# Last stage of a decoder layer: a buffer for every tile, GpSimd left out, two of four expert rows summed on TensorE

## The diff under test

Each tile gets a buffer of its own for its four rows, so the loads are issued at the start without waiting, tile by tile, and each tile has semaphores of its own. ScalarE makes ten diagonal matrices (`pick`), two for each tile, with the gates of the third and fourth chosen rows on the diagonal. TensorE multiplies those two rows by them into the banks that hold gates times `b2`; VectorE adds only the first two rows itself. Gain and shift go from GpSimd to VectorE, which does them for tile c - 1 in the middle of the norm of tile c.

```diff
-        self.arena = self.sb(ctx, "combine_arena", [128, 6 * SLOT])
+        self.arena = self.sb(ctx, "combine_arena", [128, 8 * SLOT])
...
         def _(sp):
-            sp.dma_start(x1[:, 0:NC, :], x1d[0:TP].rearrange("(c p) d -> p c d", p=128)).then_inc(s_ld, 16)
-            sp.dma_start(x1[0:TS, NC, :], x1d[TP:T]).then_inc(s_ld, 16)
-            sp.dma_start(b2, t["moe_b2"][0]).then_inc(s_ld, 16)
-            sp.dma_start(lng, t["ln2_g"][0].partition_broadcast(128)).then_inc(s_ld, 16)
-            sp.dma_start(lnb, t["ln2_b"][0].partition_broadcast(128)).then_inc(s_ld, 16)
-            for c in range(2):
-                load_rows(sp, c)
+            sp.dma_start(b2, t["moe_b2"][0]).then_inc(s_b2, 16)
             for c, (a, R) in enumerate(TILES):
-                if c + 2 < NT:
-                    sp.wait_ge(s_r, c + 1)
-                    load_rows(sp, c + 2)
+                sp.dma_start(x1[0:R, c, :], x1d[a:a + R]).then_inc(s_x1[c], 16)
+                sp.dma_start(rows[c][0:R], ybuf[TOPK * a:TOPK * (a + R)].rearrange("(q k) d -> q k d", k=TOPK)).then_inc(s_rows[c], 16)
+                if c == 0:
+                    sp.dma_start(lng, t["ln2_g"][0].partition_broadcast(128)).then_inc(s_gain, 16)
+                    sp.dma_start(lnb, t["ln2_b"][0].partition_broadcast(128)).then_inc(s_gain, 16)
...
         def _(pe):
-            pe.wait_ge(s_ld, 80)
+            pe.wait_ge(s_b2, 16)
             for c, (a, R) in enumerate(TILES):
                 if c >= 4:
                     pe.wait_ge(s_r, c - 3)
                 for h in range(2):
-                    last = pe.matmul(m.bank[0:R, 2 * (c % 4) + h, :], GT[:, a:a + R], b2[:, h * 512:(h + 1) * 512], start=True, stop=True)
+                    pe.matmul(m.bank[0:R, 2 * (c % 4) + h, :], GT[:, a:a + R], b2[:, h * 512:(h + 1) * 512], start=True, stop=False)
+                pe.wait_ge(s_pk, 2 * c + 2)
+                pe.wait_ge(s_rows[c], 16)
+                for k in range(2):
+                    for h in range(2):
+                        last = pe.matmul(m.bank[0:R, 2 * (c % 4) + h, :], pick[0:R, c, k, 0:R], rows[c][0:R, 2 + k, h * 512:(h + 1) * 512],
+                                         start=False, stop=(k == 1))
                 last.then_inc(s_mm, 1)
...
         def _(dve):
-            dve.wait_ge(s_ld, 80)
+            def finish(c):
+                x, bn, R = norm.tile(c)
+                dve.wait_ge(norm.s_xn, c + 1)
+                dve.tensor_tensor(x, x, lng[0:R], ALU.mult).then_inc(norm.s_g, 1)
+                dve.wait_ge(norm.s_g, c + 1)
+                dve.tensor_tensor(x, x, lnb[0:R], ALU.add).then_inc(s_n, 1)
...
-                for k in range(TOPK):
-                    ins = dve.scalar_tensor_tensor(x, rows[c % 2][0:R, k, :], gates[0:R, c, k:k + 1], x, ALU.mult, ALU.add)
+                for k in own:
+                    ins = dve.scalar_tensor_tensor(x, rows[c][0:R, k, :], gates[0:R, c, k:k + 1], x, ALU.mult, ALU.add)
...
                 norm.statistics(dve, c)
+                if c == 0:
+                    dve.wait_ge(s_gain, 32)
+                else:
+                    finish(c - 1)
                 norm.factors(dve, c)
+            finish(NT - 1)
...
         def _(act):
+            for c, (a, R) in enumerate(TILES):
+                for k in range(2):
+                    act.activation(pick[0:R, c, k, 0:R], m.ident[0:R, 0:R], ACT.Identity, scale=gates[0:R, c, 2 + k:3 + k]).then_inc(s_pk, 1)
             for c in range(NT):
                 norm.root(act, c)
                 norm.scale(act, c)
-
-        @block.gpsimd
-        def _(pool):
-            pool.wait_ge(s_ld, 80)
-            for c in range(NT):
-                norm.finish(pool, c)
```

More of the change, by code:

```diff
@@ L2608, in combine @@
         st = Stage(nc, ctx, "f")
[L2609 to L2614, removed]
+        rows = [m.slot(i).rearrange("p (k d) -> p k d", k=TOPK) for i in range(4)] + [m.slot(4).rearrange("p (k d) -> p k d", k=TOPK)]
@@ L2615, in combine @@
+        x1 = m.arena[:, 5 * SLOT:5 * SLOT + NT * D].rearrange("p (c d) -> p c d", c=NT)
+        rest = m.arena[:, 5 * SLOT + NT * D:8 * SLOT]
+        lng, lnb, bn, b2 = rest[:, 0:D], rest[:, D:2 * D], rest[:, 2 * D:2 * D + 64], rest[0:NE, 2 * D + 64:3 * D + 64]
+        pick = rest[:, 3 * D + 64:3 * D + 64 + NT * 2 * 128].rearrange("p (c k q) -> p c k q", c=NT, k=2)
+        s_b2, s_gain, s_mm, s_v, s_out, s_r, s_pk = (st.sem(n) for n in ("b2", "gain", "mm", "v", "out", "r", "pk"))
         norm = LayerNorm(st, bn, lng, lnb, x1)
@@ L2616, in combine @@
         s_n = norm.s_n
-        s_rows = [st.sem(f"rows{i}") for i in range(2)]
+        s_x1, s_rows = ([st.sem(f"{n}{i}") for i in range(NT)] for n in ("x1_", "rows"))
+        own = range(2)
         block = ctx.enter_context(nc.Block())
-        def load_rows(sp, c):
-            a, R = TILES[c]
-            sp.dma_start(rows[c % 2][0:R], ybuf[TOPK * a:TOPK * (a + R)].rearrange("(q k) d -> q k d", k=TOPK)).then_inc(s_rows[c % 2], 16)
         @block.sync
         def _(sp):
-            sp.dma_start(x1[:, 0:NC, :], x1d[0:TP].rearrange("(c p) d -> p c d", p=128)).then_inc(s_ld, 16)
-            sp.dma_start(x1[0:TS, NC, :], x1d[TP:T]).then_inc(s_ld, 16)
-            sp.dma_start(b2, t["moe_b2"][0]).then_inc(s_ld, 16)
-            sp.dma_start(lng, t["ln2_g"][0].partition_broadcast(128)).then_inc(s_ld, 16)
-            sp.dma_start(lnb, t["ln2_b"][0].partition_broadcast(128)).then_inc(s_ld, 16)
-            for c in range(2):
-                load_rows(sp, c)
-            for c, (a, R) in enumerate(TILES):
-                if c + 2 < NT:
-                    sp.wait_ge(s_r, c + 1)
-                    load_rows(sp, c + 2)
+            sp.dma_start(b2, t["moe_b2"][0]).then_inc(s_b2, 16)
+            for c, (a, R) in enumerate(TILES):
+                sp.dma_start(x1[0:R, c, :], x1d[a:a + R]).then_inc(s_x1[c], 16)
[4 more added lines that the diff above has]
+            for c, (a, R) in enumerate(TILES):
@@ L2654, in _ @@
             link = linker(dve, s_v)
-            dve.wait_ge(s_ld, 80)
+            def finish(c):
[4 more added lines that the diff above has]
+                dve.tensor_tensor(x, x, lnb[0:R], ALU.add).then_inc(s_n, 1)
             for c, (a, R) in enumerate(TILES):
                 x = x1[0:R, c, :]
+                dve.wait_ge(s_x1[c], 16)
                 dve.wait_ge(s_mm, c + 1)
@@ L2660, in _ @@
                                               m.bank[0:R, 2 * (c % 4):2 * (c % 4) + 2, :], ALU.mult, ALU.add))
-                dve.wait_ge(s_rows[c % 2], 16 * (c // 2 + 1))
-                for k in range(TOPK):
-                    ins = dve.scalar_tensor_tensor(x, rows[c % 2][0:R, k, :], gates[0:R, c, k:k + 1], x, ALU.mult, ALU.add)
-                    if k < TOPK - 1:
+                dve.wait_ge(s_rows[c], 16)
+                for k in own:
+                    ins = dve.scalar_tensor_tensor(x, rows[c][0:R, k, :], gates[0:R, c, k:k + 1], x, ALU.mult, ALU.add)
+                    if k < own[-1]:
                         link(ins)
```

## What the kernel has to compute

```python
y = jnp.zeros((n_tok, d), jnp.float32).at[buf_tok].add(yb.reshape(rows, d) * buf_gate[:, None])   # four expert rows per token, each times its gate; yb holds act @ w2[e] + b2[e]
...
f = _moe(x.reshape(n * L, D), ...).reshape(n, L, D)
x = _layernorm(DEEPNORM_ALPHA * x + f, prm['ln2_g'], prm['ln2_b'])
```

## Where the time went without the edit

| | before |
|---|---|
| median of 3 runs, us | 2816.98 (2813.73 to 2824.76) |
| the profiled execution, us | 2808.66, span 2807.0 |
| last stage: first load issued, end of span | at 2723.07 us, at 2807.0 us |
| VectorE, from tile 1's first sum to tile 2's | 2747.20 to 2759.96 us |
| VectorE, the bank added to `x1` (L2659) | 1.21 us |
| VectorE, statistics of a tile (L2163, two halves) | 1.30 us |
| VectorE and ScalarE, small steps of the norm of one tile | 1.0 us |
| ScalarE, scaling a tile (L2185) | 1.24 us |
| moved by DMA from 2720 to 2807 us | 13.98 MB |
| moved by DMA from 2730 to 2740 us | 408 GB/s |

### One profiled run, no edit

How to read it: one execution, slowest core, us unless ns; L and a number is a source line. 1 busy time by engine, 2 the same in 40 slices (tenths; PEclk the granted TensorE clock), 3 DMA queues, 4 the chain that set the end, 5 groups by cost and what they waited for, 6 DMA issues and landing times. The chain is left out here.

```text
span 2807.0 us, 35407 instructions
## 1 busy us (share of the span) xinstructions
PE 2311.5 (82%) x13331; PEld 2014.9 (72%) x13331; DVE 1811.3 (65%) x1721; ACT 1357.0 (48%) x1283; POOL 332.6 (12%) x224
## 2 busy tenths in 40 slices
PE   6988887658768697758873999999999999999962
PEld 6988786658666597658852777777777877777750
DVE  2117543627755154445435888988889888888848
ACT  2115444253242255123312677777777777777741
POOL 0000102004300000010123011110111111111104
PEclk8889998879886799769976999999999999999985
DMA  3213225642145543354233899999999999999953
GB/s 109 65 39 100 69 80 162 202 133 72 32 128 161 156 126 114 136 197 138 76 122 128 306 370 369 368 376 370 378 374 375 370 367 369 372 369 368 372 217 133
DMA packets 288394, 615.25 MB, mean 219 GB/s; under 512 B 25876, under 2 KB 181952, under 8 KB 254572
## 3 DMA queue, kind: packets, MB, share of 16 engines
q1 hardware_dynamic: 254972, 554.68, 54.9%
q0 software_dynamic: 12112, 34.30, 3.2%
q10 hardware_dynamic: 21216, 24.95, 2.5%
HBM read 549.86 MB, written 66.64 MB: 220 GB/s over the span
## 5 line engine op out<-in xcount | busy, mean ns | idle before, releaser
L2514 DVE TENSOR_TENSOR ew_lo<-ew_raw,ew_hi 128x2048 fp32r<-128x2048 f32 x384 | 874.7, 2289 | 142.3 <-ACT ew_hi L2563 141.3
L2563 ACT CAST ew_hi<-ew_raw 128x2048 fp32r<-128x2048 f32 x384 | 732.8, 1916 | 288.4 <-PE bank L2466 223.2
L362 PE MATMUL bank<-x_hi,p_hi 128*128 128x256 f32 (+1 forms) x1184 | 370.7, 313 | 124.7 <-DVE p_lo L340 59.0
L362 PE MATMUL bank<-x_lo,p_hi 128*128 128x256 f32 (+1 forms) x1184 | 356.6, 301 | 0.0
L362 PE MATMUL bank<-x_hi,p_lo 128*128 128x256 f32 (+1 forms) x1184 | 355.0, 300 | 0.0
L362 PEld LDWEIGHTS bank<-x_hi,p_hi 128*128 128x128 f32 x1184 | 248.0, 209 | 145.2 <-issue 66.5
L2466 PE MATMUL bank<-ew_hi,ex_hi 128*128 128x512 f32 x1024 | 279.5, 395 | 0.4 <-DVE ex_lo L2519 0.4
L2466 PE MATMUL bank<-ew_hi,ex_lo 128*128 128x512 f32 x1024 | 275.4, 391 | 0.0
L2466 PE MATMUL bank<-ew_lo,ex_hi 128*128 128x512 f32 x1024 | 273.7, 389 | 0.0
L362 PEld LDWEIGHTS bank<-x_lo,p_hi 128*128 128x128 f32 x1184 | 247.9, 209 | 2.1 <-issue 2.1
L362 PEld LDWEIGHTS bank<-x_hi,p_lo 128*128 128x128 f32 x1184 | 246.1, 208 | 0.0
(11 more groups left out here) (485 smaller groups left out, 3915.1 us busy)
## 6 DMA issues: line engine op xcount, KB each, us to landing
ew_raw<-in_moe_w SPq DMA_DIRECT2D x384, 1024.0 KB, 7.1
p_raw<-in_w_in SPq DMA_DIRECT2D x74, 512.0 KB
columns<-p_out ACTq DMA_DIRECT2D x74, 260.0 KB, 2.1
pa_w_raw<-in_w_in SPq DMA_DIRECT2D x10, 1024.0 KB
combine_arena<-choice_out SPq DMA_DIRECT2D x4, 2048.0 KB, 13.2
mg_gate<-columns SPq DMA_DIRECT2D x24, 260.0 KB, 4.2
cs_kv<-in_cache_kv_w SPq DMA_DIRECT2D x3, 2048.0 KB, 14.3
rows<-p_rows ACTq DMA_DIRECT2D x20, 256.0 KB, 2.3
```

The costliest lines, as they stand in the source:

```text
L362: last = pe.matmul(out[:, 0:b - a], w[:, i % 2, k, :], x[:, k, a:b], start=(k == 0 and j == 0), stop=(k == KT - 1 and j == 2))
L2514: dve.tensor_tensor(m.w_lo[:, p % RING, :], m.raw[:, p % RAW, :], m.w_hi[:, p % RING, :].bitcast(F32), ALU.subtract).then_inc(s_lo, 1)
L2563: act.copy(m.w_hi[:, p % RING, :], m.raw[:, p % RAW, :]).then_inc(s_hi, 1)
```

## Measured

New time over old: 0.9923, so faster.

| | before | after |
|---|---|---|
| median of 5 runs each, us | 2817.41 (2813.73 to 2824.76) | 2797.03 (2791.27 to 2803.48) |
| ratio | | 0.9923, 95% interval 0.9902 to 0.9944 |
| the profiled execution, us | 2808.66, span 2807.0 | 2803.48, span 2801.8 |
| first load of the last stage issued at, us | 2723.07 | 2737.74 |
| last stage, from there to the end of the span, us | 83.9 | 64.1 |

The kernel became 20 us faster, 0.77% by the ratio. The two profiled executions alone would mislead: their spans differ by only 5.2 us, because the part ahead of the last stage, which the change doesn't touch, took 14.7 us longer in the second. The stage itself is 19.8 us shorter, and the medians agree with it (20.4 us; the interval of the ratio is 15.8 to 27.6 us).

What follows compares the result with a forecast made beforehand. VectorE bounds the last stage: TensorE's matmuls for tile 1 end at 2746 us, four tiles at 8.5 us reach 2780, scaling, gain, shift and store reach 2786.5, 20.5 us earlier. Predicted 2796.5 us, range 2789 to 2804.

Steps and rivals of the forecast that it cites:

- Sums beside GpSimd: VectorE in the last stage: two sums a tile take 3.26 us beside GpSimd; with GpSimd idle, the two left take 1.30 each.
- The strongest way to no gain: Last stage: the 3.26 us sums don't come from GpSimd; a tile costs 12.4 us, about 2813 us overall; no separate chance.
- VectorE's time for a tile: Last stage: 8.5 us against 12.8, from bank 1.2, two sums 2.6, statistics 1.3, gain and shift 2.4, small steps 1.0.
- The small steps: VectorE's remaining short instructions in each tile of the last stage, put at 1.0 us.
- TensorE's passes: TensorE in the last stage: matmuls 0.85 us apart at the low clock, four on expert rows 3.4 us, a tile 5.1.
- second rival: TensorE's products over 128 rows cost twice those over 32: 10.2 us a tile, some 2805 us; no separate chance.
- What followed: End of the last stage, after VectorE's tiles: scaling 1.2 us, gain and shift 2.4, the store to the end 2.7.

## Afterwards

### Why the prediction was right, and where its terms were not

**The main cause.** VectorE sets the pace of the last stage, and a tile costs it 8.24 us instead of 12.76: 3.9 us less because no sum is held up by GpSimd any more, 2.6 us less for the two sums that TensorE took, 2.4 us more for gain and shift, and 0.4 us less in the small steps. The gain is 18.1 us over the four tiles after the first. Beside it, tile 0 is done 2.6 us earlier, VectorE waits 3.1 us ahead of tile 1, and the end is 2.3 us shorter: 18.1 + 2.6 - 3.1 + 2.3 = 19.9 us, against 83.9 - 64.1 = 19.8 us measured for the stage and 20.4 us between the medians. The prediction said 20.5 us and 2796.5 us for the whole, by the same mechanism; measured were 2797.03 us.

**Sums beside GpSimd: right.** The prediction put the two sums of 3.26 us in each tile down to GpSimd. With gain and shift taken off GpSimd and nothing else changed, all four sums of a tile took 5.25 us together instead of 9.16, and the stage 74.0 us instead of 83.9. The strongest way to no gain, another cause of those sums, is excluded by it. The Trainium skill, "SBUF — State Buffer", in "Who interferes with whom", says that a VectorE instruction with two SBUF inputs and a GpSimd instruction that reads SBUF exclude each other for a whole instruction. This case's traces agree: 3.26 us for a 1.30 us sum, 3.2 to 3.3 us for a GpSimd instruction of 2.34 us, and no change in the statistics, which have one input (1.29 us in either case).

**VectorE's time for a tile: right, a little high.** 8.5 us were forecast, 8.24 measured. The small steps were put at 1.0 us as in the kernel before. With the gain's multiplication between the statistics and the factors, ScalarE's square root runs beside it, and its wait is gone.

**TensorE's passes: the term that was mis-sized.** The prediction took the spacing of 0.85 us in the trace for that of matmuls, and so gave the four on a tile's expert rows 3.4 us and a whole tile 5.1 us. It is the spacing of passes, that is of records in the trace, of which a float32 matmul has two: the trace of before counts 16 where the code has 8, and the one after 32 where it has 16. The four matmuls of a tile therefore take 8 passes, 6.8 us at the low clock and 3.4 at the high one. Measured were 5.65 us on tile 0, where the granted clock went from 0.50 to 0.98 part way, and 5.37 on tile 1, where it was high at the start, 0.58 over 2758 to 2762 us, and 1.00 from there on.

The Trainium skill, "FP8 and Floating Point Precision", TensorE Precision Notes, states four passes for true float32. The records here agree if the array takes one column in a clock, which no run here shows: 0.43 us at 2.4 GHz is about 1024 clocks for 512 columns, so a record has room for two such passes and a matmul for four.

Had the clock stayed at 1.2 GHz throughout, a tile would need 12 passes, 8 on the rows and 4 on `b2`. By an estimate from their spacing that is 10.2 us, more than VectorE's 8.24, and TensorE would have bounded the stage. The prediction knew 10.2 us a tile only as its second rival, with another reason, products over 128 rows at twice the price of those over 32. By that reason the rival's own sum is 6.8 + 1.7 = 8.5 us a tile, since the products with `b2` keep their price. With the true count of passes the 10.2 us were nearer than the text made them.

**Why the sum held in spite of it.** VectorE's work on tile 1 could begin only when TensorE was done with tile 1's rows, so tile 1 decides what the start costs. From the landing of its rows to VectorE's start TensorE needed 5.5 us and not 3.5. The rows landed 19.2 us into the stage, forecast 19.4, and VectorE began tile 1 at 24.6 us instead of 22.9. The four tiles from there were 0.26 us shorter each, which gave 1.0 us back: VectorE ended tile 4 at 57.6 us, forecast 57. What followed took 6.5 us, as forecast, so the stage became 64.1 us long against 63.4. One error of 2 us was partly made up for by others of the opposite sign, which was luck. The error would have been larger at the low clock throughout (6.8 us of passes instead of 5.4); that the clock would rise was not part of the prediction.

**What each part was worth.** The prediction priced the change as one thing. Buffers and load order alone saved 6.5 us of the stage, the two rows on TensorE alone 6.3, gain and shift on VectorE alone 9.9. Taken out of the whole change, the two rows on TensorE were worth 3.6 us (67.7 us with all four on VectorE) and leaving GpSimd out 1.0 us (65.1 us with gain and shift put back there). The change without its buffers and load order was not run. The parts overlap: the long sums can be got rid of only once, and of two remaining sums only one waits for GpSimd. The two rows on TensorE also need the buffers and the early loads: with the old two buffers and the old order of loads and stores VectorE waited for TensorE ahead of three later tiles, 9.5 us in all. All of these are single executions, so differences of about 1 us are not certain.

### What to carry to other kernels

Before moving work from an engine, look at which of its instructions are long and what ran beside them: freeing a sum of 3.26 us from what held it up gave 1.96 us here, more than the 1.30 us of taking a whole sum away. Moving work to another engine puts that engine into the start-up chain, at the clock it has there, and needs buffers deep enough that it can run ahead; price it for the first tile apart from the rest. Count the records in the trace against the instructions in the code before a spacing is used as a price.

### What the runs showed of the hardware that was not expected

TensorE's granted clock stayed at 0.50 through this stage's passes over `b2` where nothing else ran on it. With all four rows on VectorE it made 20 passes without a gap over 32 partitions, 17.52 us long:

```profile
2737.00:2756.00 19.00, 17.52 (x20) 5.50 (x20) 11.63 (x14) 1.44 (x2) 0.00 (x0) 0.50 1.02 403
```

The kernel before shows the same 17.52 us at 0.50, and so do the one with only its loads and buffers changed and the one with only gain and shift moved. In the changed kernel the granted clock was 0.50 in the first 4 us of the passes over the expert rows, which use 128 partitions, and 0.98 after them. It was 0.58 over 2758 to 2762 us, after TensorE had been idle for 2.2 us ahead of tile 1. The Trainium skill, "TensorE: Matmul & The Clock Gate", in "What's actually happening", gives the same two levels, 1.2 and 2.4 GHz; the stretches here agree with 0.50 and 0.98 to 1.00.

The start of the last stage, after instructions that are the same in all of these kernels, lay anywhere from 2723.07 to 2737.74 us in eight profiled executions. Between the first and the last scatter of the experts' stage the profile after took 11.5 us longer than the one before, and in three stretches of 100 us of it the granted clock was 0.95 to 0.98 instead of 1.00. What made it so is left open; a difference of 20 us had to be read from the stage itself.
